# The retention state updated by VectorE in one pass, with a chunk's decay moved into the mask, the first score and eps

**Trace summary.** How to read it: one execution, slowest core, us unless ns; L and a number is a source line. 1 busy time by engine, 2 the same in 40 slices (tenths; PEclk the granted TensorE clock), 3 DMA queues, 4 the chain that set the end, 5 groups by cost and what they waited for, 6 DMA issues and landing times.

```text
span 698.7 us, 13775 instructions; the slowest of 8 cores (693.5 to 698.7 us)
## 1 busy us (share of the span) xinstructions
PE 622.5 (89%) x3930; PEld 314.5 (45%) x3930; DVE 445.6 (64%) x1271; ACT 369.7 (53%) x724; POOL 378.8 (54%) x344
## 2 busy tenths in 40 slices
PE   0179878899898999899998999899989999899984
PEld 0123334455454555455554455455445555455431
DVE  1035636766866666766686766766676667777635
ACT  1133256556365666656656566656665665554342
POOL 2145541456454666566665666566666665665630
PEclk9999999899999999999999999999999999999988
DMA  8999996312222122122222222222212221111113
GB/s 139 200 327 189 181 173 130 122 61 91 91 92 77 64 81 82 63 91 91 91 91 91 92 91 91 86 87 80 75 40 92 91 92 61 61 61 62 61 61 151
DMA packets 24369, 70.84 MB, mean 101 GB/s; under 512 B 2152, under 2 KB 7656, under 8 KB 24296
## 3 DMA queue, kind: packets, MB, share of 16 engines
q1 hardware_dynamic: 16280, 57.38, 24.2%
q0 software_dynamic: 8016, 12.58, 12.3%
HBM read 65.76 MB, written 16.78 MB: 118 GB/s over the span
## 4 chain that ended last, share of the span: by engine, by line
DVE 31%; PE 28%; issue 17%; ACT 9%; POOL 6%; DMA 6%; DVEq 1%; ACTq 1%; POOLq 0%; SPq 0%
PE pr L355 7%; DMA stage<-w_ada 5%; PE pq L355 5%; PE pq L416 5%; PE p L355 4%; DVE Bt L880 3%; ACT junk L700 3%; POOL lnr L243 3%; DVE y L865 3%; ACT onb L678 3%; DVE gnst L825 3%; DVE lnst L825 3%; PE pq L423 2%; DVE gnb L850 2%; POOL zr L279 2%
## 5 line engine op out<-in xcount | busy, mean ns | idle before, releaser
L355 PE MATMUL pr<-w_in_sb,hT 128*128 128x512 bf16 x760 | 176.4, 382 | 0.5 <-ACT vh L669 0.5
L355 PE MATMUL pq<-w_in_sb,hT 128*128 128x512 bf16 x512 | 119.2, 386 | 12.2 <-DVE tmpz L924 12.2
L355 PE MATMUL p<-w_in_sb,hT 128*128 128x512 bf16 x520 | 123.8, 382 | 0.0
L416 PE MATMUL pq<-w_out_sb,yT 128*128 128x512 bf16 x480 | 108.4, 379 | 1.9 <-DVE tmpz L924 1.1
L355 PEld LDWEIGHTS pr<-w_in_sb,hT 128*128 128x128 bf16 x760 | 72.2, 98 | 78.2 <-issue 4.2
L284 POOL TENSOR_TENSOR xb<-xb,tmpz 128x1024 f32<-128x1024 f32 x28 | 66.2, 2365 | 47.1 <-DVE tmpz L924 47.1
L678 ACT ACTIVATE onb<-p,gnb,gnr 128x128 bf16<-128x128 f32 x128 | 48.2, 457 | 76.3 <-DVE gnb L850 76.3
L355 PEld LDWEIGHTS pq<-w_in_sb,hT 128*128 128x128 bf16 x512 | 50.4, 100 | 77.1 <-issue 21.1
L669 ACT ACTIVATE vh<-pr,lnb,lnr 128x128 f32<-128x128 f32 x120 | 45.2, 458 | 72.2 <-DVE lnb L840 72.2
L249 POOL TENSOR_TENSOR vln<-vh,lngB 128x512 bf16<-128x512 f32 x32 | 40.6, 1269 | 69.6 <-ACT vh L669 66.0
L416 PEld LDWEIGHTS pq<-w_out_sb,yT 128*128 128x128 bf16 x480 | 45.3, 97 | 63.6 <-issue 12.9
(11 more groups left out here) (131 smaller groups left out, 1009.3 us busy)
## 6 DMA issues: line engine op xcount, KB each, us to landing
xf<-x SPq DMA_DIRECT2D x32, 512.0 KB, 4.7
xb<-x SPq DMA_DIRECT2D x32, 512.0 KB, 3.9
out<-xb SPq DMA_DIRECT2D x32, 512.0 KB, 2.9
w_in_sb<-w_in POOLq DMA_DIRECT2D x10, 512.0 KB, 28.5
stage<-w_ada POOLq DMA_DIRECT2D x8, 512.0 KB, 13.5
stage<-w_ada POOLq DMA_DIRECT2D x2, 1024.0 KB, 48.9
wo_stage<-w_out SPq DMA_DIRECT2D x4, 512.0 KB, 6.5
xb<-w_in SPq DMA_DIRECT2D x3, 512.0 KB, 11.7
```

Source lines behind the costliest of these rows:

```text
L355: ins = e.matmul(ps, lhsT=hT[c % 3][:, k, :], rhs=w_in[:, k, col0:col0 + 512], start=(k == 0), stop=(k == 7))
L416: ins = e.matmul(b_z(c)[:, half * 512:(half + 1) * 512], lhsT=yT[c % 3][:, k * 128:(k + 1) * 128], rhs=w_out[:, k, half * 512:(half + 1) * ...
```

**Timings so far.**

| | before |
|---|---|
| time, median of 3 | 698.62 us |
| time of the profiled execution / span of its slowest core | 700.91 / 698.7 us |
| spans of the 8 cores | 693.5 to 698.7 us |
| mean granted TensorE clock, core 0 | 0.978 |
| PE busy | 622.5 us (89%) |
| DVE busy | 445.6 us (64%) |
| POOL busy | 378.8 us (54%) |
| ACT busy | 369.7 us (53%) |
| one pass in the middle, w_out product to w_out product | 18.1 us |

**Task.**

```python
D_MODEL, BATCH, SEQ, CHUNK = 1024, 16, 2048, 128      # 4 retention heads of 128
h    = rmsnorm(x, g_pre) * (1 + scale) + shift        # scale, shift, gate from c
gu, gv, gg, rq, rk, rv, rg = split(h @ w_in)          # 7 x 512 columns
# gMLP branch: u * (tril(w_s) LN(v) + b) * silu(gg), in chunks of 128
# retention branch, per head, in chunks of 128 (gamma = 1 - 2**(-5 - h)):
q, k   = rotary(rq), rotary(rk) * 128**-0.5
intra  = (q k^T * gamma**(i - j) for j <= i) @ v
states = scan(lambda S, kv: (S * gamma**128 + kv, S), kv_chunk)
cross  = gamma**(i + 1) * q @ states
o      = group_layernorm(intra + cross, eps=1e-6) * silu(rg)
x      = x + gate * rmsnorm(concat(y_gmlp, o) @ w_out, g_post)
```

**Change tried.** GpSimd's `state` and its buffers `S` and `gCt` are gone. VectorE computes `T = T * gC + kv` by head in four instructions, and ScalarE copies `T`, which is `S / gC`. So that all terms of the output have the same scale, the mask becomes `cmask4` (ones divided by `gC`, by head), the first score is multiplied by `1 / gC` and eps by `gamma**-256`.

```diff
@@ gpsimd
-            for h in range(4):
-                e.memset(gCt[:, h * 128:(h + 1) * 128], gC[h])
-            def state(g):
-                e.wait_ge(s_["dve_T"], n_state(g))
-                if g % NCH > 0:
-                    e.wait_ge(s_["act_sb"], n_state(g - 1))
-                e.tensor_tensor(out=S[:], in0=T[:], in1=gCt[:], op=ALU.mult).then_inc(s_["pool_S"], 1)
...
                 if g < G:
-                    if has_state(g):
-                        state(g)
                     gnr_(g)
@@ scalar, s_bf
-                e.wait_ge(s_["pool_S"], n_state(g))
+                e.wait_ge(s_["dve_T"], n_state(g))
                 if g >= 1:
                     e.wait_ge(s_["pe_o"], g + (1 if g % NCH else 0))
-                e.activation(out=Sbf[:], in_=S[:], func=AF.Copy).then_inc(s_["act_sb"], 1)
+                e.activation(out=Sbf[:], in_=T[:], func=AF.Copy).then_inc(s_["act_sb"], 1)
@@ vector, mask
-                e.tensor_tensor(out=h4(msT[:]), in0=h4(p3), in1=cmask[:].unsqueeze(1).to_broadcast([128, 4, 128]),
+                e.tensor_tensor(out=h4(msT[:]), in0=h4(p3), in1=h4(cmask4[:]),
                                 op=ALU.mult).then_inc(s_["dve_msk"], 1)
@@ vector, state
                 if g > 0:
-                    e.wait_ge(s_["pool_S"], n_state(g - 1))
+                    e.wait_ge(s_["act_sb"], n_state(g - 1))
                 if n == 0:
                     e.tensor_copy(out=T[:], in_=p4).then_inc(s_["dve_T"], 1)
                 else:
-                    e.tensor_tensor(out=T[:], in0=S[:], in1=p4, op=ALU.add).then_inc(s_["dve_T"], 1)
+                    e.wait_ge(s_["dve_T"], n_state(g - 1))
+                    for h in range(4):
+                        hs = slice(h * 128, (h + 1) * 128)
+                        ins = e.scalar_tensor_tensor(out=T[:, hs], in0=T[:, hs], scalar=gC[h], in1=p4[:, hs], op0=ALU.mult, op1=ALU.add)
+                    ins.then_inc(s_["dve_T"], 1)
@@ vector, once, ahead of the loop
+            e.wait_ge(s_["dve_s4"], 2)
+            e.tensor_tensor(out=s4[:], in0=s4[:], in1=cpk[0:NB, C_GI:C_GI + 4], op=ALU.mult).then_inc(s_["dve_s4"], 1)
...
+            for h in range(4):
+                ins = e.tensor_scalar(out=cmask4[:, h * 128:(h + 1) * 128], in0=cmask[:], scalar1=1.0 / gC[h], scalar2=None, op0=ALU.mult)
+            ins.then_inc(s_["dve_ws"], 1)
+            e.wait_ge(s_["dve_ws"], 2)
@@ constants
-    epsp = (EPS * gam[None, :] ** (-2.0 * (t[:, None] + 1.0))).astype(np.float32)
+    epsp = (EPS * gam[None, :] ** (-2.0 * (t[:, None] + 1.0 + 128.0))).astype(np.float32)
+    gCi = np.broadcast_to((gam ** -128.0).astype(np.float32)[None, :], (128, 4))
```

More of the change, by code:

```diff
@@ L22 @@
 TWO_PI_SAFE = 6.283185
-C_GPRE, C_EPSP, C_GKV, C_INVF, C_CT, C_X0, C_POS, C_BS, C_BA, C_P0, C_GG, C_GN, C_N = 0, 8, 12, 16, 80, 96, 112, 144, 148, 172, 173, 181, 185
+C_GPRE, C_EPSP, C_GKV, C_INVF, C_CT, C_X0, C_POS, C_BS, C_BA, C_P0, C_GG, C_GN, C_GI, C_N = 0, 8, 12, 16, 80, 96, 112, 144, 148, 172, 173, 181, 185, 189
 N0, LO = 3, 4
@@ L34 @@
     "dve_ug dve_yg dve_rot dve_vp dve_msk dve_T dve_zr dve_zt dve_res "
-    "pool_r0 pool_rs pool_gr pool_yr pool_lr pool_ln pool_rot pool_res pool_S pool_zr"
+    "pool_r0 pool_rs pool_gr pool_yr pool_lr pool_ln pool_rot pool_res pool_zr"
 ).split()
@@ L83, in build_program @@
         msT = sb("msT", [128, 512], BF16)
-        T, S = sb("T", [128, 512]), sb("S", [128, 512])
+        T = sb("T", [128, 512])
         Sbf = sb("Sbf", [128, 512], BF16)
@@ L91, in build_program @@
         gp = [sb(f"gp{i}", [128, D]) for i in range(NB)]
-        lngB, gCt = sb("lngB", [128, 512]), sb("gCt", [128, 512])
+        lngB, cmask4 = sb("lngB", [128, 512]), sb("cmask4", [128, 512])
         wo_stage = sb("wo_stage", [128, D])
@@ L193, in _ @@
             front(7)
-            e.wait_ge(s_["dve_s4"], 2)
+            e.wait_ge(s_["dve_s4"], 3)
             load(s4b[:], s4[1:2, :], "s4")
@@ L308, in _ @@
             rot(1)
-            state(0)
             lnr_(0)
@@ L316, in _ @@
             lnr_(2)
-            state(1)
             yr(0)
@@ L1067, in _consts @@
     cmask = (t[None, :] >= t[:, None]).astype(np.float32)
-    return gkv, epsp, invf, dict(cmask=cmask, ident=np.eye(128, dtype=np.float32))
+    return gkv, epsp, gCi, invf, dict(cmask=cmask, ident=np.eye(128, dtype=np.float32))
 _NC_CACHE = {}
@@ L1081 @@
     nc = _NC_CACHE["nc"]
-    gkv, epsp, invf, cst = _consts()
+    gkv, epsp, gCi, invf, cst = _consts()
     shared = dict(
@@ L1088 @@
     base[:, C_EPSP:C_EPSP + 4], base[:, C_GKV:C_GKV + 4], base[:, C_INVF:C_INVF + 64] = epsp, gkv, invf
+    base[:, C_GI:C_GI + 4] = gCi
     base[:, C_BS:C_BS + 4], base[:, C_BA:C_BA + 24] = bs.T, b_ada.reshape(24, 128).T
```

**Estimate beforehand.** It took TensorE and VectorE's stretch from mask to second rotary product as both tight; 0.1 us in each of 28 updates, 2.8 us, plus 0.3 us ahead of the loop: 698.6 + 3.1 = 701.7 us, range 697 to 707.

**After the run.** Run time went down by 0.59%.

| | before | after |
|---|---|---|
| time, median | 699.4 us (6 runs) | 695.75 us (6 runs) |
| ratio after / before | | 0.9941, 95% interval 0.992 to 0.9962 |
| profiled execution / span of its slowest core | 700.91 / 698.7 us | 694.79 / 693.3 us |
| spans of the 8 cores | 693.5 to 698.7 us | 688.7 to 693.3 us |
| VectorE busy | 445.6 us | 440.6 us |

The kernel is 0.6% faster by the ratio, and 3.65 us by the medians; 701.7 us, slower, had been forecast. `tmpz` is VectorE's scaling of a chunk's `w_out` product, done once a pass.

The account below looks back on a forecast made before the run.

Parts of the forecast that it names:

- What bounds the pass: Steady loop: TensorE almost without a gap and VectorE without idle from mask to second rotary product; lengthening that stretch lengthens the pass.
- The cost of the four pieces: VectorE's state update: four 128-column pieces at 1.13 us replace one 512-column add of 0.68 us, +0.45 us a pass.
- The sign of the forecast: Whole kernel: net slower, 701.7 us; chances slower 0.44, within 0.5% 0.46, faster by over 0.5% 0.10.
- What the multiply's removal gives back: VectorE's 128x4 add, held until GpSimd's decay multiply ends: without the multiply about 0.39 us a pass comes back.
- TensorE's own part: TensorE's x transpose waits for T, starts about 0.3 us later; 0.1 to 0.15 us a pass stays.
- The small instructions ahead of the loop: Ahead of the loop: five more small instructions add 0.3 us.
- The strongest way to the other side: VectorE's pieces overlap to about 0.9 us, TensorE's work sets the limit, 28 x 0.16 us won: 694 us; faster 0.10.

**Why the kernel got faster, and where the prediction failed.**

The main cause: in the kernel before, a tiny add of VectorE (128x4, ahead of GroupNorm's rsqrt) stood still for 0.39 us in most passes, until GpSimd's decay multiply beside it had ended. It lies on the stretch of VectorE's work, from the mask of the scores to this add, that TensorE waits for (4.35 us before, 4.16 after). The change removed the multiply and so the wait, and paid 0.19 us for four pieces of state where one add had stood: 0.2 us net a pass. With a 1.27 us multiply put back into the kernel after, which nobody needs but which ends 0.2 us after the add could have, the kernel took 699.77 us, ratio 1.0012 (0.9996 to 1.0028): the gain was gone, though all else of the change was kept. With a 1.04 us multiply in the same place, which ends before it can hold the add, it took 696.83 us, ratio 0.9965 (0.9948 to 0.9982). And the kernel before, with nothing changed but the order of two GpSimd instructions so that the multiply ran earlier, took 693.13 us, ratio 0.9917 (0.9885 to 0.9949).

Point by point:

- **What bounds the pass**: right. TensorE and VectorE were both tight, and whatever lengthened VectorE's stretch from the mask to the add lengthened the kernel: the before, the after and six variants of them fall in the order of that stretch, but for differences within their intervals, from 3.96 us (691.44 us) to 4.38 us (699.77 and 700.73 us).
- **The cost of the four pieces**: this is the step that failed. The state's update in four pieces was taken as +0.45 us a pass from the nearest row, four instructions of the same operation and width that took 1.13 us. The pieces took 0.87 us, where the one add had taken 0.68, so +0.19 us; one piece was 279 ns against 344 ns in the row that was borrowed. That row added a per-partition scalar from SBUF, read PSUM first and wrote bf16; the state's pieces take their factor as a number. Which of these makes the difference was not tried. The sign of the forecast hung on it: 0.45 against 0.39 is a loss, 0.19 against 0.39 is a gain.
- **What the multiply's removal gives back**: 0.39 us a pass was forecast, and the add fell from 0.55 to 0.16 us. Right, and so was the reading that the add was held until GpSimd's instruction was through.
- **TensorE's own part, 0.1 to 0.15 us a pass because its x transpose waits for the state**: it did not come. It rested on the cost of the pieces: the state was to end 0.45 us later. It ended 0.2 us later, TensorE's transpose of the next x, which waits for it, began 1.73 us after the mask's start instead of 1.70, and the product with `w_out` followed TensorE's own work without a gap.
- **The small instructions ahead of the loop**: 0.3 us was forecast; the first product of the output part on VectorE (`ug`) began 1.5 us later on core 2, at 104.09 instead of 102.60 us, of which the rows of the new instructions and the gap behind them account for less than 1 us. The rest stands in waits for TensorE ahead of them, and I can't give it to the change.
- **The strongest way to the other side**: it had the right mechanism. It said that pieces of about 0.9 us would cost 0.22 us against 0.39 given back, that TensorE's own work would then be the limit, 0.16 us below the pass, and that the time would be 694 us. The ordinary pass fell by 0.12 us and the time to 695.75 us. It was given too small a chance: faster stood at 0.10.

How 0.2 us a pass becomes the measured gain: an ordinary pass falls only from 18.14 to 18.02 us (from one scaling of the `w_out` product, `tmpz`, to the next), since TensorE's own instructions then stand end to end. In the rows after, 16 matmuls of 512 columns start 3.45 us before the next group (337.99 to 341.44), 0.216 us each, and 8 transposes take 0.45 us of start-to-start time (343.39 to 343.84), 0.056 us each; a pass has 72 of the first and 44 of the 128-column kind, 72 x 0.216 + 44 x 0.056 = 18.0 us. The Trainium skill, TensorE: Matmul & The Clock Gate, section "Wait — 56ns, not 53.3ns?", gives 215.7 and 55.6 ns for these two back to back, and the trace agrees. The passes in which VectorE also makes a table of sines go both ways. Of the six such passes of the steady loop on core 2, three fell (20.94, 20.59 and 20.58 us, all to 20.38) and three grew (20.60 to 20.74, 20.82 to 20.96 and 20.60 to 20.73), and some passes beside them grew too (18.14 to 18.37). In the first of those that grew, VectorE waits 0.60 us ahead of its product `y` where it had waited 0.25; why was not followed up. With one add in place of the four pieces (the decay left out) the ordinary passes are 18.0 us too, but the table passes are 20.2 us, and the kernel takes 691.44 us: there is more to win outside the ordinary passes.

Part of the gain goes with TensorE's clock. Before the change the granted clock was at its lower level (1.2 GHz) for 3.4 us behind one of the table passes, on all eight cores. Windows of 216 to 222 us, core 2, the kernel before:

```profile
core 2: us, PE busy (x) PEld busy (x) DVE busy (x) ACT busy (x) POOL busy (x), PEclk, DMA share, GB/s
...
216.00:222.00 6.00, 5.52 (x23) 2.40 (x24) 3.46 (x16) 2.37 (x5) 3.37 (x2) 0.72 0.36 121
```

and the kernel after:

```profile
216.00:222.00 6.00, 5.87 (x45) 3.25 (x44) 4.40 (x19) 2.60 (x8) 2.28 (x2) 1.00 0.69 195
```

TensorE's timeline at that point, the kernel before and then the kernel after, core 2:

```profile
216.48 5.30 PE L355 MATMUL pq<-w_in_sb,hT 128*128 128x512 bf16 x16 [2.28 <-DVE tmpz L924]
```

```profile
213.69 3.61 PE L343 MATMUL pq<-w_in_sb,hT 128*128 128x512 bf16 x16 [1.84 <-DVE tmpz L916]
```

TensorE had stood idle for 2.28 us ahead of these matmuls before the change and for 1.84 us after it. The pass took 19.3 us and takes 18.0. The length of the idle time alone does not decide it, as two cores of the kernel after show near 440 us, core 4 and then core 2:

```profile
441.44 5.30 PE L343 MATMUL pq<-w_in_sb,hT 128*128 128x512 bf16 x16 [2.43 <-DVE tmpz L916]
```

```profile
438.67 3.61 PE L343 MATMUL pq<-w_in_sb,hT 128*128 128x512 bf16 x16 [2.42 <-DVE tmpz L916]
```

Behind the same idle time core 4 runs at the lower level and core 2 does not. Why the spell near 217 us went away is therefore not shown. Five of the eight cores of the kernel after have such a spell near 440 us instead, and their spans are 690.8 to 693.3 us against 688.7 to 690.3 us for the three without. The kernel before with GpSimd's two instructions swapped keeps the 19.3 us pass on seven of eight cores and is still 6.2 us faster than before, so the clock is a part of the gain and not its main cause.

On core 2, which gained 5.7 us of span, 27 passes of the loop went from 512.6 to 509.0 us, the 1.3 us of the clock's spell near 217 us among them, and the loop's first `tmpz` came 2.1 us earlier; between 128 and 141 us the mean granted clock was 0.74 before and 1.00 after. Core 2 was one of the luckier ones. By the medians of the eight cores the loop's first `tmpz` came 1.5 us earlier (153.3 to 151.8 us), the 27 passes took 2.3 us less (512.6 to 510.3), and the rest 0.3 us more (28.6 to 28.9). The 2.3 us go with the shorter stretch, as the median core has one spell of the lower clock in these passes before and after. The 1.5 us lie where the lower clock was granted for 3.4 to 10.2 us on every core before (between 100 and 153 us) and for none or 3.4 us after; what of the change did that was not tried.

**What to carry to other kernels.**

Before you price an instruction, look at what the neighbour engine is doing in the same microsecond: a VectorE instruction on four columns that takes 0.55 us and ends with a GpSimd instruction is waiting for it, and moving the GpSimd instruction in its own list may be all that is needed (here 6.2 us, more than the change itself). Where a forecast's sign hangs on one borrowed duration, give both signs a fair chance. An engine that is full in ordinary passes caps what a shorter path can give there; the rest comes from the passes that it does not fill.

**What the runs showed of the hardware.**

The wait of VectorE for GpSimd does not need two SBUF tensors on VectorE's side. The 128x4 add with a second SBUF tensor took 0.55 us beside the multiply, and the same add with a number instead took 0.57 us, ending with the multiply both times. The Trainium skill, SBUF — State Buffer, section "Who interferes with whom", says that a VectorE instruction with two SBUF inputs contends with a GpSimd instruction that reads SBUF, and that `tensor_scalar`, which can enter the modes that use two ports, can contend too. The trace agrees that both were held, 0.55 and 0.57 us; which ports they used no row shows.

Instructions of VectorE with a tensor in PSUM did not wait: with a GpSimd multiply moved some 5 us earlier in the pass, the state's four pieces beside it took 0.87 us and the rotary product 1.22 us, their usual times. Neither did a one-column one: the `tensor_scalar` on 128x1 behind the scaling of hT took 0.14 us beside a GpSimd instruction of 1.27 us, in the kernel before as in the others.

The 128x4 add is not the only tiny instruction that is held. The `scalar_tensor_tensor` of 128x4 that makes GroupNorm's offset (`gnb`) takes 0.97 us in most passes of the kernel before and 0.98 in the kernel after, where its shortest is 0.16 us, and it ends with GpSimd's first instruction on the rotary terms (`qk`). The kernel after, core 4:

```profile
337.86 1.27 POOL L255 TENSOR_TENSOR qk<-At,Bt 128x512 bf16<-128x512 f32 x1 [0.18 <-DVE Bt L868]
...
338.17 0.98 DVE L838 SCALAR_TENSOR_TENSOR gnb<-gnmv,gnr 128x4 f32<-128x4 f32 x1
```

That instruction ends at 339.13 and the `gnb` one at 339.15. The change left this wait as it was, and no run moved it, so what it costs is open.

GpSimd's multiply of 128x512 took 1.04 us when both operands were the same tile and 1.27 us when they were two, and this 0.23 us decided whether VectorE was held: the shorter one ended at 352.11 us, inside the 0.16 us that the add needs from 352.00, and the longer one 0.2 us after the add could have.
